# Residual rows of the first norm spread by TensorE, and a 17th expert chunk loaded ahead

**Profile.** One profiled execution on the slowest core, in us unless ns is written; L12 is line 12 of the kernel. 1 busy time (PEld: TensorE's weight loads), 2 busy tenths in 40 slices (PEclk: granted clock), 3 DMA queues, 4 the chain that ended last, 5 costly groups with the idle time before them and its releaser, 6 DMA issues.

```text
span 1639.8 us, 19837 instructions
## 1 busy us (share of the span) xinstructions
PE 1538.3 (94%) x7823; PEld 1074.8 (66%) x7823; DVE 649.6 (40%) x989; ACT 491.9 (30%) x798; POOL 137.4 (8%) x186
## 2 busy tenths in 40 slices
PE   7999899999999999999999989998899998898896
PEld 6788678888888888886667778776443343343332
DVE  6565755343334336665426444356102201201203
ACT  5634534222222224235434433224110010010012
POOL 3000000000000001143102110001500000000001
PEclk9999899999999999999999999999899999999998
DMA  6221223333323327243102112338699999999994
GB/s 210 92 88 54 76 64 103 85 97 102 103 92 94 98 77 198 88 119 93 43 26 78 40 52 78 128 103 341 281 421 421 421 421 421 422 421 421 421 421 169
DMA packets 136777, 306.91 MB, mean 187 GB/s; under 512 B 7448, under 2 KB 97440, under 8 KB 112752
## 3 DMA queue, kind: packets, MB, share of 16 engines
q1 hardware_dynamic: 132320, 294.99, 48.2%
q0 software_dynamic: 3792, 10.15, 2.2%
q10 hardware_dynamic: 576, 0.50, 0.1%
HBM read 299.32 MB, written 4.56 MB: 185 GB/s over the span
## 4 chain that ended last, share of the span: by engine, by line
PE 82%; DMA 8%; DVE 5%; issue 2%; ACT 2%; SPq 0%; ACTq 0%; DVEq 0%
PE bank L1964 12%; PE bank L1966 12%; PE bank L1965 12%; PE bank L1184 11%; DMA RING<-w_down 7%; PE bank L1972 4%; PE bank L1973 4%; PE bank L1974 4%; PE bank L1205 4%; PE bank L2013 3%; PE bank L2129 2%; PE bank L2114 2%; PE bank L1983 2%; PE bank L1985 2%; PE bank L1984 2%
## 5 line engine op out<-in xcount | busy, mean ns | idle before, releaser
L1964 PE MATMUL bank<-XH,WH 128*128 128x512 f32 x768 | 302.3, 394 | 5.1 <-DVE XL L1789 2.0
L1966 PE MATMUL bank<-XH,WL 128*128 128x512 f32 x768 | 299.1, 389 | 0.0
L1965 PE MATMUL bank<-XL,WH 128*128 128x512 f32 x768 | 298.9, 389 | 0.0
L1610 DVE TENSOR_TENSOR WL<-RAW,WH 128x2048 fp32r<-128x2048 f32 (+1 forms) x90 | 191.8, 2131 | 143.0 <-ACT WH L1408 143.0
L1184 PE MATMUL bank<-RING,XS 128*64 128x512 f32 x496 | 223.0, 596 | 13.3 <-issue 11.7
L1185 PE MATMUL bank<-RING,XS 128*64 128x512 f32 x504 | 226.9, 597 | 0.0
L1408 ACT ACTIVATE WH<-RAW 128x2048 fp32r<-128x2048 f32 (+1 forms) x90 | 160.0, 1778 | 143.4 <-PE bank L1974 117.4
L1964 PEld LDWEIGHTS bank<-XH,WH 128*128 128x128 f32 x768 | 144.2, 188 | 38.4 <-issue 5.3
L1966 PEld LDWEIGHTS bank<-XH,WL 128*128 128x128 f32 x768 | 144.1, 188 | 30.5
L1965 PEld LDWEIGHTS bank<-XL,WH 128*128 128x128 f32 x768 | 144.3, 188 | 29.3 <-issue 0.2
L1184 PEld LDWEIGHTS bank<-RING,XS 128*64 128x64 f32 x496 | 63.9, 137 | 143.5 <-issue 141.2
(11 more groups left out here) (359 smaller groups left out, 2290.6 us busy)
## 6 DMA issues: line engine op xcount, KB each, us to landing
RING<-w_gu SPq DMA_DIRECT2D x125, 1024.0 KB, 25.2
RING<-w_down SPq DMA_DIRECT2D x62, 1024.0 KB, 25.3
RAW<-w_in SPq DMA_DIRECT2D x66, 512.0 KB, 4.8
RAW<-w_ffn_in SPq DMA_DIRECT2D x44, 512.0 KB, 4.8
RAW<-w_ffn_out SPq DMA_DIRECT2D x20, 512.0 KB, 4.4
RAW<-w_out SPq DMA_DIRECT2D x16, 512.0 KB, 4.4
RAW<-w_branch SPq DMA_DIRECT2D x24, 256.0 KB, 3.0
RAW<-w_memkv SPq DMA_DIRECT2D x8, 512.0 KB, 4.0
```

What stands on the lines that cost most here:

```text
L1610: V.tensor_tensor(WL[:, u % 2, :n], RAW[:, u % 2, :n], WH[:, u % 2, :n].bitcast(F32), ALU.subtract).then_inc(s["w_lo"], 1)
L1964: T.matmul(bank[:, :st.nt], wh[:, k, c], hi, start=k == 0, stop=False)
L1965: T.matmul(bank[:, :st.nt], wh[:, k, c], lo, start=False, stop=False)
L1966: ins = T.matmul(bank[:, :st.nt], wl[:, k, c], hi, start=False, stop=k == st.K - 1)
```

**Starting point.**

| what | value |
| --- | --- |
| median of 3 runs | 1643.95 us |
| profiled execution: own time / span | 1641.59 us / 1639.8 us |
| TensorE matmul busy | 1538.3 us (94%) |
| VectorE / ScalarE / GpSimd busy | 649.6 / 491.9 / 137.4 us |
| mean granted TensorE clock | 0.988 |
| DMA rate in slices 30 to 39 of 40 | 421 GB/s, 422 in one |
| chain that ended last: TensorE / DMA | 82% / 8% |

**Computes.**

```python
mix = jnp.einsum('bsd,de->bse', merged, w_out[l])
x = layer_norm(DN_ALPHA * x + mix, ln1_g[l], ln1_b[l])
ffn = expert_choice_ffn(x, w_router[l], w_gate_up[l], w_down[l])
x = layer_norm(DN_ALPHA * x + ffn, ln2_g[l], ln2_b[l])

def expert_choice_ffn(x, w_router, w_gate_up, w_down):
    logits = jnp.einsum('btd,de->bte', x, w_router)
    aff = jax.nn.softmax(logits, axis=-1)
    gate, idx = lax.top_k(jnp.swapaxes(aff, 1, 2), cap)          # cap = 64
    xs = x[bidx, idx]
    h = jnp.einsum('becd,edf->becf', xs, w_gate_up)
    hg, hu = jnp.split(h, 2, axis=-1)
    ye = jnp.einsum('becf,efd->becd', jax.nn.silu(hg) * hu, w_down)
    return jnp.zeros_like(x).at[bidx, idx].add(ye * gate[..., None])
```

**Patch.**

`LNR` moves from 24 KB to 40 KB, into the place of chunk 6's second half and chunk 11's first half. Its contents no longer come by a broadcast DMA of two rows: one small DMA puts both rows as 16 rows of 128 numbers into `ROW1`, and in the second half of stage G0, after the gate-up products of chunks 9, 11, 13 and 15, TensorE spreads a quarter of them each time into a PSUM bank with four matmuls against a broadcast column of the identity; ScalarE copies the bank to `LNR` and applies alpha on the way, which GpSimd did before. GpSimd starts on `X` when the four copies are done. The old place at 24 KB takes chunk 9, which leaves the ring, so that the ring's 13 buffers and four single ones hold 17 chunks. ScalarE's wait for `xal` moves from the first use of `HT` to the first use of `YHM`.

```diff
-            for n, kbs in ((6, (36, 40)), (11, (44, 32)), (14, (48, 52)))}
+            for n, kbs in ((6, (36, 40)), (9, (24, 28)), (11, (44, 32)), (14, (48, 52)))}
-    LNR = at("LNR", 24, [P, 2, D])
+    LNR = at("LNR", 40, [P, 2, D])
+    ROW1 = at("ROW1", 96, [16, P])
-        for n in (*ringed[RS - 2:], 6, 14, 11):
+        for n in (*ringed[RS - 2:], 6, 9, 14, 11):
             load(n)
...
         def outputs(g):
...
+            if g == 0:
+                wait(act, "xal", total)
...
         def hidden(g):
-            if g == 0:
-                wait(act, "xal", total)
...
         tokens(0, range(4))
+        for q in range(4):
+            act.wait_ge(row1_ps, q + 1)
+            A(LNR[:, q // 2, 512 * (q % 2):512 * (q % 2) + 512], TR[1][:, :], ACT.Copy, scale=ALPHA).then_inc(spread1, 1)
...
         def hidden(g, scattered):
             pe.wait_ge(hm, 2 * g + 2)
+            if g == 0:
+                pe.wait_ge(spread1, 4)
...
+        def spread_residual_rows(q):
+            if q:
+                pe.wait_ge(spread1, q)
+            else:
+                pe.wait_ge(rows1_in, 16)
+                pe.wait_ge(s["colg"], 1)
+            for h in range(4):
+                ins = T.matmul(TR[1][:, P * h:P * h + P],
+                               ident[0:16, 4 * q + h:4 * q + h + 1].to_broadcast([16, P]), ROW1[:, :],
+                               start=True, stop=True)
+            ins.then_inc(row1_ps, 1)
...
+                if (kind, x) == ("G", 0) and c > 8:
+                    spread_residual_rows(c // 2 - 4)
...
-                for i in range(2):
-                    pool.dma_start(LNR[:, i, :], rows[1 + i].partition_broadcast(P)).then_inc(rows_in, 16)
+                pool.dma_start(ROW1[:, :], rows[1:3].rearrange("i (k c) -> (i k) c", c=P)).then_inc(rows1_in, 16)
...
-                pool.wait_ge(rows_in, 48)
-                pool.wait_ge(s["colg"], 1)
-                pool_chain.link(nc.gpsimd.tensor_scalar(LNR[:, :, :], LNR[:, :, :], ALPHA, 1.0, ALU.mult, ALU.mult))
+                pool.wait_ge(spread1, 4)
```

More of the change, by code:

```diff
@@ L229, in build @@
     win_in = sem("win_in")
-    rows2_in = sem("rows2_in")
+    rows1_in, rows2_in = sem("rows1_in"), sem("rows2_in")
     wr_in = sem("wr_in")
@@ L686, in build @@
     row_ps, spread = sem("row_ps"), sem("spread")
+    row1_ps, spread1 = sem("row1_ps"), sem("spread1")
     (used, oht, ssr, gth, xsc, su, hm, tp, hc, yh, yl, sct, acc) = (
```

**Estimate beforehand.** The weights' DMA, full at 421 GB/s from 1175 us on, was taken to set the time; 2.5 us gained less 0.4 us for late refills, about 2 us, gave 1641.8 us, range 1638.8 to 1644.8.

**Effect.** The edit hardly moved the run time (+0.31%).

The changed kernel takes 1647.55 us (median of 6 runs, 1645.32 to 1649.38) where the kernel before takes 1643.03 us in the runs beside it: ratio 1.0031, 95% interval 1.0018 to 1.0043, slower by 3 to 7 us. The profiled execution has a span of 1643.5 us, 3.7 us more than before (the part ahead of the experts' first refill happened to be 1.6 us shorter), and it shows where the time went.

What follows compares the result with a forecast made beforehand.

Steps and rivals of the forecast that it cites:

- the 0.4 us taken back for late refills: Ring at the experts' start: chunk 9 frees no buffer, so the 13th refill, due at 29.9 us, issues at about 30.3.
- The gain of the 17th chunk: Weights' DMA: a 1 MB chunk loaded ahead fills idle time and leaves the full stream, ending the kernel 2.5 us sooner.
- The price of a spread: TensorE in stage G0: four matmuls take 0.6 us per spread, 2.4 us for all four, mostly hidden behind the stream.
- The strongest way to slower: Stage G0: each spread holds TensorE 2 us, refills 6 us late, kernel about 1647.5 us; chance of slower 0.06.
- GpSimd and the early loading: GpSimd's eight passes start some 27 us later, end near 1215 us, no cost; chunks loaded ahead arrive about as early.

**Why the prediction was wrong.**

The forecast was 1641.8 us, 2 us faster; the kernel became about 5 us slower. The main cause: the sixteen small fp32 matmuls by which TensorE spreads the rows delay it in stage G0, the first expert products, where its pace decides when ring buffers come free for the next weights. The refills that the first chunk pair of the next stage, G1, sets free came 36.9 us after the first refill instead of 28.5 us, 8.4 us late, and the weights' DMA ran dry for about 7 us, most of it from 1200 us on. With those matmuls alone left out the kernel took 0.9997 of the time before (0.9989 to 1.0006), against 1.0031 (1.0018 to 1.0043) with them.

The step that failed is the 0.4 us taken back for late refills. The prediction named that mechanism, and counted that the 13th refill, due 29.9 us after the first, would come at 30.3 us. It came at 36.9 us. Of the 6.6 us between, 2.4 are spreads priced at half of what they took, 1.9 a longer wait for ScalarE and 1.7 a lower clock of TensorE, both put at nothing; the last 0.6 us are the count itself, since the trace of the kernel before has these refills at 28.5 us, which with its 2.4 us gives 30.9. The doubled price alone would have made 2.8 us of the 0.4 us and a forecast of about 1644.3 us, so the terms left out weigh more than half.

**The gain of the 17th chunk: right, and lost.** The prediction took 2.5 us for one chunk less in the full stream. With the chunk loaded ahead and no spreads, the time from the first refill of the ring to the end fell from 469.9 to 467.4 us, and the kernel took 0.9989 of the time before. In the changed kernel this gain is cancelled: with the spreads but without the 17th chunk it took 1.0034, the same as with it. The chunk that left the ring for a buffer of its own took one load out of the stream but also one free buffer out of the stretch in which the stream starts. As that stretch ran dry, the two cancelled.

**The price of a spread: half of what it took.** "Four matmuls of that shape should take 0.6 us", by a row of eight transposes in 1.22 us. But the eight transposes have eight records and four spread matmuls have eight as well: each of these ordinary fp32 matmuls has two. They took 1.15 us and set the next pair back by 1.23 us: 4.8 us in all against the 2.4 us forecast. The kernel before had the fitting row: its spread of the second norm's rows, eight matmuls near the end, has 16 matmul records, and a quarter of it, two matmuls with four records, takes 1.12 us. By the line of that spread (engine, records, ns least/median/most):

```profile
L1158 PE MATMUL bank<-CST x16: 374/374/478, 1561.7 to 1577.3; 8*128 8x256 f32 x16
```

and by the line of the new one:

```profile
L1178 PE MATMUL bank<-ROW,CST x32: 270/270/372, 1182.0 to 1196.9; 16*128 16x128 f32 x32
```

**What the prediction left out.** Beside the 2.4 us more for the spreads, two terms were not seen. ScalarE's row copies stand ahead of its load of Silu's table, which had run in idle time before; TensorE's wait ahead of stage G1 grew from 0.79 to 2.69 us. And TensorE's granted clock averaged 0.66 from 1200 to 1205 us, where it had been 1.00: part of that stretch ran at 1.2 GHz, and the first pair of G1 took 1.7 us longer. With the table loaded ahead of the copies the wait was 1.27 us, the clock stayed at 1.00 and the time from the first refill to the end was 472.1 instead of 475.2 us; the intervals of the measured times do not separate those two kernels.

Added up in bytes: over 91.66 us from the first refill the changed kernel moved 378 GB/s, the kernel before 414. The difference is 3.3 MB, or 7.8 us at 421 GB/s; less 2.5 us for the chunk loaded ahead this gives 5.3 us, which is the whole difference between 475.2 and 469.9 us. By stretches of 5 us against 421 GB/s, 0.8 us of the loss lie between 1190 and 1195 us (352 GB/s), 6.2 us between 1200 and 1210 us (49 and 267 GB/s) and 0.9 us between 1230 and 1240 us (382 and 385 GB/s).

**The strongest way to slower: named, and too small a chance given.** It was spreads of 2 us each, refills some 6 us late, 1647.5 us; slower had a chance of 0.06. That is the mechanism. That the time fits as well is luck: a spread held TensorE for 1.2 us and not 2, and the 8.4 us came about as 4.8 of matmuls, 1.9 of wait and 1.7 of clock.

**GpSimd and the early loading: right.** GpSimd's passes start 29 us later and end near 1218 us, and nothing waited for them. The chunks loaded ahead were there in time: no product of stage G0 waited for a DMA.

The table load's length is one place where a page can be held against the trace. The Trainium skill, in "ScalarE activation tables: per-element evaluation and per-set limits" under "What a function is on this engine", puts two functions in different sets one load of 1283 ns apart. The trace agrees: the load here has 1283 ns.

**What to carry to other kernels.**

When a prefetched stream starts from a full ring, look at the first turn of the ring by itself: TensorE's pace there can set when buffers come free, even where the stream sets the pace later on. Price a new operation by a row of the same operation, type and engine; a transpose and an ordinary fp32 matmul with the same 128x128 output differed by two here (0.15 and 0.29 us). And see what a new instruction pushes back in its engine's stream: a table load that was hidden behind a wait can land on the path.

**What the runs showed of the hardware that was not expected.**

The lower clock came with a wait of 2.69 us that followed the spreads, in two profiled executions (with 17 and with 16 chunks loaded ahead). It did not come with a wait of 1.27 us after the same spreads, nor with a wait of 2.70 us in the kernel without the spread matmuls. What besides the wait's length decides was not tried.

While GpSimd worked over `X`, VectorE's one-hot comparisons slowed down; before, none took more than 691 ns. By the line in the changed kernel (ns least/median/most):

```profile
L933 DVE TENSOR_TENSOR OHT<-SLOT,IOTA x8: 681/685/2837, 1152.5 to 1402.9; 128x512 fp32r<-128x512 f32 x8
```

The two that fell into GpSimd's passes took 4.94 us together instead of 1.28, and single passes of GpSimd took 2.80 instead of 2.35 us. It cost nothing here, since their reader came later. The Trainium skill says in "GPSIMD Engine Reference", section "Key points", that GpSimd shares its SBUF interfaces with VectorE and contends with VectorE instructions that have two SBUF inputs; the comparison has two, and the trace agrees.
